# Moving one scaling pass of attention from ScalarE to VectorE, with a new order of small passes at the start and in the expert visits

## The edit

Four things change. At the start, ScalarE casts the first unit before its first square root instead of after it, and VectorE makes the `fold` table, the first low split and the split of the low-rank columns ahead of `plain_rows` (before, the fold table was made beside the first projection, and the low-rank split behind `plain_rows`). In expert visits 6 and 7 the two copies of the spilled rows move behind the splits. The context reciprocal and modulation move from visit 9 to the end of visit 8, and with them the sums that they need. In attention the scaling of the first head's rows moves from ScalarE (`halved`) to VectorE, right behind the reciprocal of the sums.

```diff
--- before.py
+++ after.py
@@ -520,7 +520,6 @@
         IN1 = (0, 2, 3, 4, 5, 1, 6, 7)
         ADA = {"f1a": (4, 8, 17, 10, 1), "f1b": (12, 3, 1, 1, 0), "f2a": (16, 8, 17, 10, 1), "f2b": (24, 3, 1, 1, 0),
                "l1_f1a": (27, 8, 9, 5, 2), "l1_f1b": (35, 1, 1, 1, 0)}
-        CONTEXT_ROOT = 9
         MOE_QUARTERS = (5, 6, 8, 10, 13, 14, 15, 16)
         VISIT_LOADS = {1: (7, 8), 2: (9, 10), 3: (11, 12), 4: (13,), 5: (14,), 6: (15,)}
 
@@ -544,7 +543,7 @@
                 return [], None
             if ada == "moe":
                 q0, q1 = MOE_QUARTERS[n:n + 2] if n + 1 < len(MOE_QUARTERS) else (0, 0)
-                return [(q // 4, q % 4) for q in range(q0, q1)], {1: 0, 3: 1, 4: 2, 9: 3}.get(n)
+                return [(q // 4, q % 4) for q in range(q0, q1)], {1: 0, 3: 1, 4: 2, 8: 3}.get(n)
             first, chunks, quarters, units, start = ADA[ada]
 
             def until(n):
@@ -906,9 +905,9 @@
                     act.dma_start(vec_rows[r0:r0 + n, :], src).then_inc(ld_rows, 16)
             for l in range(2):
                 act.dma_start(bada_rows[:, l, :], a["b_ada_2"][l].rearrange("(r c) -> r c", c=P)).then_inc(ld_rows, 16)
+            split_hi(0)
             act.wait_ge(ld_x, 48)
             nc.scalar.activation(root_one[:, :], one, ACT.Sqrt)
-            split_hi(0)
             n0 = norm_of["mix1"]
             for k in range(KD):
                 act.wait_ge(rows_out.sem, rows_out.at(2 + k // 2))
@@ -1042,10 +1041,6 @@
                 if v == VISITS - 1:
                     nc.scalar.activation(root_one[:, :], one, ACT.Sqrt)
                 split_hi(u + 4)
-                if v in (6, 7):
-                    act.wait_ge(ev["spilled"], 2 * (v - 6) + 1)
-                    nc.scalar.copy(xb_hi[:, 4 * (v - 6):4 * (v - 6) + 4, :], ps[:, 6, :].rearrange("p (d t) -> p d t", d=4)
-                                   ).then_inc(ev["xb_high"], 1)
                 if v == VISITS - 1:
                     hidden_high(STEPS - 1)
                 if v:
@@ -1058,6 +1053,10 @@
                         act.wait_ge(ev["ctx_half"], 1)
                     for k in range(4 * (v - 4), 4 * (v - 4) + 4):
                         nc.scalar.activation(square_row(k), h2[:, k, SEQ:T2], ACT.Square).then_inc(ev["ctx_sq"], 1)
+                if v in (6, 7):
+                    act.wait_ge(ev["spilled"], 2 * (v - 6) + 1)
+                    nc.scalar.copy(xb_hi[:, 4 * (v - 6):4 * (v - 6) + 4, :], ps[:, 6, :].rearrange("p (d t) -> p d t", d=4)
+                                   ).then_inc(ev["xb_high"], 1)
                 if v == 7:
                     act.wait_ge(ev["ctx_ms"], 1)
                     nc.scalar.activation(rstd[:, SEQ:T2], ps[:, 4, SEQ:T2], ACT.Sqrt, bias=eps).then_inc(ev["ctx_root"], 1)
@@ -1170,13 +1169,6 @@
                         ins = nc.scalar.activation(st[:, i % 4, 3, 0:2 * nq], st[:, i % 4, 3, 0:2 * nq], ACT.Exp)
                     ins.then_inc(A["exped"].sem, 1)
 
-                def halved(i):
-                    x, t = i % 3, A["units"][i][1]
-                    act.wait_ge(A["inv"].sem, A["inv"].at(i + 1))
-                    for q, (c0, c1) in enumerate(queries_of(t)):
-                        ins = nc.scalar.activation(s[:, x, 0, c0:c1], s[:, x, 0, c0:c1], ACT.Identity, scale=st[:, i % 4, 0, q:q + 1])
-                    ins.then_inc(A["halved"].sem, 1)
-
                 def outs(i):
                     act.wait_ge(A["turned"].sem, A["turned"].at(i + 1))
                     nc.scalar.copy(pT[:, i % 2, 0, :], ps[:, 4, :]).then_inc(A["pt_first"].sem, 1)
@@ -1193,8 +1185,6 @@
                         yhi(i - 5)
                     if i < N:
                         exps(i)
-                    if 1 <= i < N + 1:
-                        halved(i - 1)
                     if i == 1:
                         u = L["out"]["u0"] + 1
                         split_hi(u)
@@ -1511,15 +1501,17 @@
                 for l in range(2):
                     ins = nc.vector.tensor_copy(b_ada[:, 72 * l:72 * l + 72, v], ps[:, 0, P + 72 * l:P + 72 * l + 72])
             ins.then_inc(rows_out.sem, 2)
-            split_lo(0)
             dve.wait_ge(rows_out.sem, rows_out.at(8))
             fin = VEC["final"][0]
+            nc.vector.reduce_sum(fold[:, :].rearrange("p (c j) -> p c j", j=32),
+                                 ident.rearrange("p (o a j) -> p o j a", o=1, j=32).to_broadcast([P, 4, 32, 4]), AX_X)
             tt(eps_sq[:, :], eps, eps, ALU.mult)
             tt(fin_eps[:, :], vec[:, fin:fin + KD], vec[:, fin:fin + KD], ALU.mult).then_inc(ev["fin_sq"], 1)
-            plain_rows("mix1", T1, 0, VEC["norm_mix"][0])
+            split_lo(0)
             dve.wait_ge(ld_small, 32)
             link(nc.vector.tensor_copy(glr_hi[:, :, :], glr_raw[:, :, :]))
             tt(glr_lo[:, :, :], glr_raw[:, :, :], glr_hi[:, :, :].bitcast(F32), ALU.subtract).then_inc(ev["low_split"], 1)
+            plain_rows("mix1", T1, 0, VEC["norm_mix"][0])
 
             def gates_of_chunks():
 
@@ -1640,8 +1632,6 @@
                     nc.vector.tensor_copy(glr[:, :], ps[:, 4, 0:T1]).then_inc(ev["low_out"], 1)
                 split_lo(i + 2)
                 if i == 0:
-                    nc.vector.reduce_sum(fold[:, :].rearrange("p (c j) -> p c j", j=32),
-                                         ident.rearrange("p (o a j) -> p o j a", o=1, j=32).to_broadcast([P, 4, 32, 4]), AX_X)
                     context(0)
                     context(1)
                 if i == 1:
@@ -1853,9 +1843,6 @@
                     if v in (2, 3):
                         ada_quarter(*work[0])
                     hidden_low(steps_of(v - 1))
-                    if v == CONTEXT_ROOT:
-                        dve.wait_ge(ev["ctx_root"], 1)
-                        nc.vector.reciprocal(rstd[:, SEQ:T2], rstd[:, SEQ:T2]).then_inc(ev["ctx_rstd"], 1)
                     if v == 1:
                         ada_quarter(*work[0])
                     split_lo(u + 3)
@@ -1874,10 +1861,6 @@
                 if v == VISITS - 1:
                     hidden_low((STEPS - 1,))
                 split_lo(u + 4)
-                if v in (6, 7):
-                    dve.wait_ge(ev["spilled"], 2 * (v - 6) + 2)
-                    nc.vector.tensor_copy(xb_lo[:, 4 * (v - 6):4 * (v - 6) + 4, :], ps[:, 7, :].rearrange("p (d t) -> p d t", d=4)
-                                          ).then_inc(ev["xb_low"], 1)
                 if v and work:
                     ada_quarter(*work[-1])
                 if 0 < v < VISITS - 1:
@@ -1885,7 +1868,13 @@
                 if v in (4, 8, 12):
                     for t in (0, 1) if v == 4 else (v // 4,):
                         tile_rest(t)
-                if v == CONTEXT_ROOT:
+                if v in (6, 7):
+                    dve.wait_ge(ev["spilled"], 2 * (v - 6) + 2)
+                    nc.vector.tensor_copy(xb_lo[:, 4 * (v - 6):4 * (v - 6) + 4, :], ps[:, 7, :].rearrange("p (d t) -> p d t", d=4)
+                                          ).then_inc(ev["xb_low"], 1)
+                if v == 8:
+                    dve.wait_ge(ev["ctx_root"], 1)
+                    nc.vector.reciprocal(rstd[:, SEQ:T2], rstd[:, SEQ:T2]).then_inc(ev["ctx_rstd"], 1)
                     modulation(0, "ffn1", 0)
                     link(tt(coef_fin[:, :], coef[:, :, 0], vec[:, fin:fin + KD], ALU.mult))
                     dve.wait_ge(ev["ctx_rstd"], 1)
@@ -2006,6 +1995,10 @@
                     if kind(2 * j) == "A":
                         link(tt(st[:, i % 4, 2, 0:n], st[:, i % 4, 2, 0:n], st[:, i % 4, 3, 0:n], ALU.add))
                     nc.vector.reciprocal(st[:, i % 4, 0, 0:n], st[:, i % 4, 2, 0:n]).then_inc(A["inv"].sem, 1)
+                    dve.wait_ge(A["inv"].sem, A["inv"].at(i + 1))
+                    for q, (c0, c1) in enumerate(queries_of(t)):
+                        ins = ts(s[:, x, 0, c0:c1], s[:, x, 0, c0:c1], st[:, i % 4, 0, q:q + 1], None, ALU.mult)
+                    ins.then_inc(A["halved"].sem, 1)
 
                 def outs(i):
                     dve.wait_ge(A["turned"].sem, A["turned"].at(i + 1))
```

## The program it belongs to

```python
def rmsnorm(x, w):
    return x * lax.rsqrt(jnp.mean(x * x, axis=-1, keepdims=True) + EPS) * w

def first_block(...):          # 16 meta tokens + 256 tokens, width 1024
    u = rmsnorm(h, norm_mix_w) @ w_in     # gates come from 16 low-rank columns of w_in
    ...
    y = sum over 16 experts of combine[:, e] * (silu(x @ w_gate[e]) * (x @ w_up[e])) @ w_down[e]

def second_block(...):         # 256 tokens and 256 context tokens, 2 layers, 16 heads of 64
    mod = silu(c) @ w_ada[l] + b_ada[l]   # shifts, scales, gates, also for the context
    ...
    # 6 windowed heads with a sink, 4 global heads, 6 neighbourhood heads
    p = exp(s - max); p = p / (sum(p) + sink term)
    out = p @ v
```

## Baseline

| | |
|---|---|
| time, median of 3 (us) | 2118.99 (2117.95 to 2120.1) |
| profiled execution: its time, its span (us) | 2120.1, 2118.0 |
| TensorE matmul busy (us) | 2053.3 (97%) |
| VectorE busy (us) | 1409.6 (67%) |
| ScalarE busy (us) | 800.5 (38%) |
| GpSimd busy (us) | 218.9 (10%) |

### Profiler output for the unedited kernel

How to read it: one execution, slowest core, us unless ns; L and a number is a source line. 1 busy time by engine, 2 the same in 40 slices (tenths; PEclk the granted TensorE clock), 3 DMA queues, 4 the chain that set the end, 5 groups by cost and what they waited for, 6 DMA issues and landing times.

```text
span 2118.0 us, 28726 instructions
## 1 busy us (share of the span) xinstructions
PE 2053.3 (97%) x11531; PEld 1750.0 (83%) x11531; DVE 1409.6 (67%) x1966; ACT 800.5 (38%) x1136; POOL 218.9 (10%) x131
## 2 busy tenths in 40 slices
PE   7989999999999999899999999999999999999998
PEld 7977877888888887578888888988888887689998
DVE  6668998678867568745688867666664245745443
ACT  4344576422222222854222222322222232554443
POOL 0010000000001101432000001000000101233431
PEclk9999999999999999999999999999999999999999
DMA  5429796466645453002656555356654334115664
GB/s 172 130 84 300 265 308 216 130 179 179 179 130 163 121 165 113 21 2 80 179 162 185 165 145 165 94 158 195 175 171 127 96 127 129 60 39 141 185 170 143
DMA packets 415034, 314.89 MB, mean 149 GB/s; under 512 B 27552, under 2 KB 373543, under 8 KB 414903
## 3 DMA queue, kind: packets, MB, share of 16 engines
q1 hardware_dynamic: 375344, 237.43, 38.5%
q10 hardware_dynamic: 39558, 75.64, 11.6%
HBM read 311.97 MB, written 1.05 MB: 148 GB/s over the span
## 4 chain that ended last, share of the span: by engine, by line
PE 86%; DVE 8%; ACT 3%; issue 1%; SPq 1%; DMA 1%; ACTq 0%; DVEq 0%
PE ps L2141 24%; PE ps L2143 24%; PE ps L2142 24%; DVE w_lo L1244 3%; PE ps L2134 2%; PE ps L2951 2%; ACT w_hi L737 2%; PE ps L2913 1%; PE ps L2687 1%; PE ps L2689 1%; PE ps L2688 1%; SPq L699 1%; DVE u_lo L1356 1%; DVE tmp_a L1348 1%; PE ps L2919 1%
## 5 line engine op out<-in xcount | busy, mean ns | idle before, releaser
L2141 PE MATMUL ps<-u_hi,w_hi 128*128 128x512 f32 (+2 forms) x2112 | 741.7, 351 | 16.9 <-DVE u_lo L1356 7.0
L2142 PE MATMUL ps<-u_lo,w_hi 128*128 128x512 f32 (+2 forms) x2112 | 730.9, 346 | 0.0
L2143 PE MATMUL ps<-u_hi,w_lo 128*128 128x512 f32 (+2 forms) x2112 | 730.8, 346 | 0.0
L1244 DVE TENSOR_TENSOR w_lo<-raw,w_hi 128x2048 fp32r<-128x2048 f32 (+1 forms) x215 | 451.5, 2100 | 219.6 <-ACT w_hi L737 219.5
L737 ACT CAST w_hi<-raw 128x2048 fp32r<-128x2048 f32 (+1 forms) x215 | 374.9, 1745 | 452.7 <-PE ps L2143 408.0
L2141 PEld LDWEIGHTS ps<-u_hi,w_hi 128*128 128x128 f32 x2112 | 403.1, 191 | 69.4 <-DVE w_lo L1244 8.6
L2143 PEld LDWEIGHTS ps<-u_hi,w_lo 128*128 128x128 f32 x2112 | 402.8, 191 | 47.8
L2142 PEld LDWEIGHTS ps<-u_lo,w_hi 128*128 128x128 f32 x2112 | 403.3, 191 | 46.6
L1270 DVE SCALAR_TENSOR_TENSOR ada_acc<-ada_w,sc_c,ada_acc 128x512 f32<-128x512 f32 x448 | 318.4, 765 | 5.7
L2141 PE MATMUL ps<-hf_hi,w_hi 128*128 128x512 f32 (+1 forms) x770 | 268.6, 349 | 0.1
L2143 PE MATMUL ps<-hf_hi,w_lo 128*128 128x512 f32 (+1 forms) x770 | 266.8, 347 | 0.0
(11 more groups left out here) (403 smaller groups left out, 2156.6 us busy)
## 6 DMA issues: line engine op xcount, KB each, us to landing
ada_w<-in_w_ada ACTq DMA_DIRECT2D x144, 512.0 KB, 3.8
raw<-in_w_ffn_gate SPq DMA_DIRECT2D x88, 512.0 KB, 4.0
raw<-in_w_ffn_up SPq DMA_DIRECT2D x88, 512.0 KB, 5.3
raw<-in_w_in SPq DMA_DIRECT2D x52, 512.0 KB, 4.9
raw<-in_w_ffn_down SPq DMA_DIRECT2D x64, 384.0 KB, 3.3
raw<-in_w_ffn_down SPq DMA_DIRECT2D x64, 320.0 KB, 3.9
raw<-in_w_expert_down SPq DMA_DIRECT2D x26, 512.0 KB, 5.1
raw<-in_w_expert_gate SPq DMA_DIRECT2D x25, 512.0 KB, 5.1
```

The source lines that it names most:

```text
L1244: tt(low, full, high.bitcast(F32), ALU.subtract).then_inc(lo_done.sem, 1)
L2141: mm(acc, w1, m_hi, start=(first and i == 0), stop=False)
L2142: mm(acc, w1, m_lo, start=False, stop=False)
L2143: ins = mm(acc, w2, m_hi, start=False, stop=(last and i == n - 1))
```

## A guess before measuring

TensorE, busy for 97% of the span, was taken as the bound; 2119 us plus 2 (start), 2 (attention, both layers) and 0.5 (expert visits) gave 2123.5 us, predicted as 2123 us, range 2118.5 to 2127 us.

## Timing with the edit

The edit cost 0.52% of the run time.

| | before | after |
|---|---|---|
| median of 5 (us) | 2118.99 (2116.7 to 2121.96) | 2130.43 (2128.28 to 2132.2) |
| span of the profiled execution (us) | 2118.0 | 2127.4 |
| TensorE matmul busy, idle (us) | 2053.3, 64.7 | 2059.0, 68.4 |
| TensorE time at the half clock within the span (us) | 53.5 | 63.3 |

The ratio is 1.0052, with a 95% interval of 1.0038 to 1.0065: slower by 11.4 us, where 4 us were forecast with an upper bound of 8. In the profiled execution the span grew by 9.4 us. The number of matmuls is the same in both (11531), and still 5.7 of the 9.4 us are TensorE busy time; idle time grew by only 3.7.

A forecast was written before the change was run, and what follows sets the result against it.

The forecast's parts named there:

- the expert visits: Expert visits: two copies, a reciprocal and the context modulation change places, taken as +0.5 us.
- The start: Start of the kernel: TensorE waits for the first normalized rows, which come 2.0 us later, counted as +2 us.
- The chain of VectorE: Start: fold, low-rank weight passes and first low split go ahead of the reciprocal, moving it from 17.56 to 19.6 us.
- the second table load: Start: ScalarE's 1.3 us table load may also follow the first cast; 1 us of delay, hidden under VectorE's 2.0.
- Attention: Both attention layers: VectorE falls behind, its probabilities copy reaches TensorE 1 to 2 us late per layer; sum +2 us.
- The filling of the pipeline: Attention, each filling: about 0.5 us won because ScalarE's splitting pass starts 0.8 us sooner.
- The strongest way to the other side: Attention: ScalarE paces the filling in both layers, so relief wins 3 us a layer, ending at 2116; chance of faster 0.07.
- Relief of ScalarE in the full stretches: Attention, 870 to 890 us, where TensorE is never idle: taking work from ScalarE gives nothing.

## Looking back

### Why the prediction was wrong

**What made the kernel slower.** Mostly the work that changed its place in the expert visits. Putting only that back took the time from 2129.2 to 2122.5 us, 6.7 of 11.1 us; alone on the kernel before it cost 4.9 us (ratio 1.0023, 1.0014 to 1.0032). Between the same two instructions of the trace TensorE runs the same 496 matmuls in 116.6 us instead of 110.5: 2.3 us more of waiting, and 3.75 us more of busy time because its granted clock in this stretch was 0.96 instead of 1.00.

**The step that failed: the expert visits were priced at 0.5 us, with no row behind it.** The prediction named the danger (the reciprocal now comes ahead of the low split of the hidden rows) and put no duration to it. The rows were there. The reciprocal takes 1.74 us, and in the kernel before TensorE was already waiting at that spot, 0.54 us for the very low split (292.80 us) behind which the reciprocal stood; there was no slack for anything put ahead of it. The wait became 2.25 us: the reciprocal and the small passes behind it hold back the low split by 2.07 us, and 1.71 of them went to the path. With this context work alone the kernel took 4.5 us more. The copies were not looked at either: the one of visit 6 empties a PSUM bank that the gather of visit 7 fills, so there is somebody who waits. It moved back by 7.4 us, and TensorE waited 1.2 us for it, in the whole change as in the kernel in which the copies alone were moved. The sums, which came forward by a visit, waited 1.3 us for the root on ScalarE; 0.9 us of it were there with the copies left in place.

**The term that was missing: the clock.** A wait was priced at its length. Behind two of the three new waits the matmuls ran start to start in 0.43 us instead of 0.23 for about 3 us, which cost 1.6 us for the first, more than its own 1.2. At the end of the visits the clock fell once more, behind a wait that is not new, and cost 1.3 us. In the whole kernel TensorE's time at the half clock rose from 53.5 to 63.3 us, worth 4.9 us, and idle time by 3.7. The trace of before warned of this with its own 53.5 us at the half clock, and the prediction had no term for them. Not every wait is followed by a fall: behind the 1.3 us wait for the root the clock stayed.

**The start: priced at 2.0 us, measured +1.7 us alone** (ratio 1.0008, 0.9999 to 1.0017). The chain of VectorE was right in its terms: the reciprocal came at 19.05 us instead of 17.56, 1.5 us later where 2.0 were summed, since the kernel's passes overlap a little and this execution began 0.2 us sooner. That the second table load would hide under VectorE's passes held too: ScalarE's root of the mean was done at 18.6 us, before VectorE was ready. The load took 1.28 us and the next instruction began 0.01 us behind it; the Trainium skill ("ScalarE: Activation LUTs", section "What ACT_TABLE_LOAD costs") adds a drain of about 1380 ns to it, and here the trace shows 1.3 us in all. That the total came near 2.0 is in part luck. With the start alone changed only 0.7 us of the delay were left at 60 us. From 60 to 130 us TensorE then ran 17.1 us at the half clock instead of 10.2, which made the kernel 3.4 us late, and most of that came back later, where the kernel before ran at the half clock and this one did less. The same start code left the kernel 2.0 us late at 108 us in one trace and 3.2 to 3.4 in three others, by where the clock fell.

**Attention: priced at +2 us, measured +0.7 us alone** (ratio 1.0004, 0.9995 to 1.0013). The mechanism was right and its sizes were off both ways. The moved scaling takes 0.49 us on VectorE (0.35 to 0.6 were estimated), VectorE comes round every 3.7 us in the windowed units, where it came round every 3.2 before, and TensorE waits for its copy of the turned probabilities. That was priced at 1 to 2 us a layer; it cost 3.7 us in layer 0 behind the filling and about 0.6 in layer 1. The filling of the pipeline in layer 0 became 2.4 us shorter, where 0.5 were counted, and not by less waiting: TensorE's idle time in it was 6.3 us against 5.7, but the kernel before ran part of it at the half clock and this one did not. Later stretches whose code is unchanged gave back another 1.2 us in the same way, so that the total stayed at +0.7 us is in part luck. The strongest way to the other side, that ScalarE paces the filling, is not borne out: one wait for its exponentials shrank by 0.8 us, a new wait of 1.6 us for VectorE's copy took its place, and in layer 1 nothing was won. Relief of ScalarE in the full stretches gave nothing, as forecast.

**What stays open.** The three parts alone sum to 7.3 us and the whole measured 11.1 to 11.4; the gap of 4 us is about what the intervals allow together. The traces show one source of such a gap. In them the parts sum to 2.1 us and the whole comes to 9.4, and 5.1 of these 7.3 us lie in two stretches. In one, from 937 to 1744 us, the code is unchanged; the kernel before ran at the half clock just ahead of the second attention, where the kernels with the start, all of the visits' work or attention changed alone and the one with the whole change did not; their clock fell earlier in that stretch and cost less. So each part alone gained 1.2 to 1.3 us and the whole change 1.2: the sum of the parts counts this gain three times. In the other, from the end of the visits through the filling of the first attention, idle time and time at the half clock differ from trace to trace, also where the code is the same. Whether it is so in the executions that were not traced is not shown, nor why the clock falls where it does.

### What to carry to other kernels

Before a pass is moved on a busy engine, look for what it is put ahead of, and whether somebody already waits there: a wait of 0.5 us in the trace of before says that the slack is gone; here 1.7 of the next 2.1 us went to the path. A copy out of PSUM has two readers, the one that needs the data and the one that needs the bank. In a kernel that keeps TensorE at 97%, a new wait can cost more than its length, because of the slow matmuls that can follow: in the visits 2.3 us more of idle time came with 3.75 us more of busy time. Compare busy times of equal numbers of matmuls to see it. And when parts of a change are measured against one kernel, look where that kernel's own clock falls: a part that merely shifts the work past such a place looks cheaper than it is.

### What the runs showed of the hardware

- A wait of 1.2 us in a stretch that is otherwise full was followed by about 3 us at 1.2 GHz (0.43 us instead of 0.23 for a matmul of 512 columns). Waits of 2.2 to 2.3 us were followed by the same in the changed kernel and with the context work alone. One of 1.3 us was not. A wait of 2.4 us was followed by a fall in the changed kernel, and one of 2.35 us at the same place in the kernel before was not.
- GpSimd's scaling of 128x512 float32 went from 1.57 us in the median (1.57 at most) to 1.86 (one piece took 3.98) once VectorE scaled its half in SBUF at the same time, with 0.43 us of overlap in a piece. All four traces with the moved scaling show it and none of the others. GpSimd had slack here, and its pieces cost TensorE 0.8 us in one wait of the changed kernel.
- The first cast on ScalarE loaded a table of its own (1.28 us) while its data were still on the way, and the square root behind it another: an order of root, then cast, had needed one.
